# Eight-core conformer and windowed-attention decoder step on Trainium2: conv traffic, mix weights, row outputs, last row tile and third norm sums moved

**Profile.** The page is one execution under the profiler, slowest core; times in us unless marked ns, Lnnn a source line. Parts: engine busy times, 40 slices in busy tenths (PEclk is TensorE's granted clock), DMA queues, the critical chain, the costliest instruction groups (busy, mean ns, idle before and its releaser), DMA issues.

```text
span 1973.1 us, 26814 instructions; the slowest of 8 cores (1954.7 to 1973.1 us)
## 1 busy us (share of the span) xinstructions
PE 1914.1 (97%) x10223; PEld 951.2 (48%) x10223; DVE 643.8 (33%) x1032; ACT 400.1 (20%) x641; POOL 128.6 (7%) x135
## 2 busy tenths in 40 slices
PE   4889999999999999999999999999999999999997
PEld 3555545555665344444444444444444444444443
DVE  4334372333321222222243504234152341414026
ACT  4555244122233112211032000000000000000013
POOL 0100000000001010010000000000000000000000
PEclk8989999999999999999999999999999999999999
DMA  8986634433445897566868897775876578664503
GB/s 220 191 213 153 124 51 75 68 65 55 75 75 62 149 116 97 101 109 135 222 80 149 128 150 128 136 114 113 150 128 123 112 128 148 96 109 68 91 17 155
DMA packets 204873, 230.78 MB, mean 117 GB/s; under 512 B 5069, under 2 KB 184253, under 8 KB 199745
## 3 DMA queue, kind: packets, MB, share of 16 engines
q0 software_dynamic: 185904, 127.93, 48.9%
q1 hardware_dynamic: 17010, 56.67, 9.1%
q10 hardware_dynamic: 1824, 44.37, 7.6%
HBM read 339.37 MB, written 61.35 MB: 203 GB/s over the span
## 4 chain that ended last, share of the span: by engine, by line
PE 93%; DMA 4%; DVE 1%; ACT 1%; issue 1%; SPq 0%; POOL 0%; DVEq 0%; POOLq 0%; ACTq 0%
PE ps L202 93%; DMA bb<-w_pw 2%; DMA bW<-w_in 1%; DMA ubd<-bubb 1%; DVE bhb L202 1%; ACT bjunk L202 1%; DMA bxb<-xown 0%; DVE bxacc L202 0%; DVE bdgc L202 0%; ACT bstats L202 0%; SPq L223 0%; POOL bW L223 0%; DVE bu L202 0%; POOLq L236 0%; ACT L202 0%
## 5 line engine op out<-in xcount | busy, mean ns | idle before, releaser
L202 PE MATMUL ps<-bmixT,bHW 128*128 128x512 bf16 x2816 | 609.6, 379 | 0.0
L202 PEld LDWEIGHTS ps<-bmixT,bHW 128*128 128x128 bf16 x2816 | 275.5, 98 | 331.8
L202 PE MATMUL ps<-bhT,bW 128*128 128x512 bf16 (+2 forms) x1792 | 353.4, 358 | 5.3 <-DVE bubb L202 4.8
L202 PE MATMUL ps<-bW,bhT 128*128 128x512 bf16 x1568 | 355.0, 379 | 0.0
L202 PE MATMUL ps<-bHW,baq 128*128 128x512 bf16 x1408 | 305.5, 379 | 0.0
L202 PEld LDWEIGHTS ps<-bhT,bW 128*128 128x128 bf16 x1792 | 178.1, 100 | 171.9 <-issue 14.4
L202 PEld LDWEIGHTS ps<-bW,bhT 128*128 128x128 bf16 x1568 | 178.7, 117 | 138.7 <-issue 1.4
L202 DVE TENSOR_TENSOR bxacc<-ps,bxacc 128x512 f32<-128x512 f32 x320 | 220.3, 691 | 66.9 <-DVE bxacc L202 34.1
L202 DVE TENSOR_TENSOR baq<-ps,bsgb 128x512 bf16<-128x512 f32 x88 | 60.9, 692 | 542.4 <-PE ps L202 542.4
L202 PEld LDWEIGHTS ps<-bHW,baq 128*128 128x128 bf16 x1408 | 137.8, 98 | 166.1
L202 ACT ACTIVATE bsgb<-ps 128x512 f32<-128x512 f32 x88 | 52.7, 599 | 792.6 <-PE ps L202 760.8
(11 more groups left out here) (102 smaller groups left out, 974.9 us busy)
## 6 DMA issues: line engine op xcount, KB each, us to landing
bW<-w_in POOLq DMA_DIRECT2D x42, 1024.0 KB, 15.0
bHW<-w_gate POOLq DMA_DIRECT2D x22, 1024.0 KB, 10.9
bHW<-w_up POOLq DMA_DIRECT2D x22, 1024.0 KB, 17.1
bHW<-w_down POOLq DMA_DIRECT2D x22, 1024.0 KB, 15.0
bU<-ubd SPq DMA_DIRECT2D x32, 258.0 KB, 6.8
bxb<-xhalo SPq DMA_DIRECT2D x8, 1024.0 KB, 10.4
bxb<-xown SPq DMA_DIRECT2D x8, 1024.0 KB, 9.9
bxacc<-xown SPq DMA_DIRECT2D x8, 1024.0 KB, 18.0
```

The costliest lines, as they stand in the source:

```text
L202: self.q[eng].append(lambda e: getattr(e, meth)(*a, **kw).then_inc(s, 1))
```

**Timings so far.**

| what | before |
|---|---|
| median time | 1976.17 us |
| fastest run | 1973.55 us |
| profiled execution: its time / its span on core 1 | 1975.49 us / 1973.1 us |
| PE busy on core 1 | 1914.1 us (97%) |
| DVE, ACT, POOL busy | 643.8, 400.1, 128.6 us |
| weight and cache queue (software) | 127.93 MB, 48.9% of 16 engines' span |

**Task.**

```python
def decoder_layer(x, pos, u_past, attend, ...):
    h = rms_norm(x, g_mix)
    z = h @ w_in                        # (N, L, 10752)
    glu = z[..., :o1] + b_glu
    u = glu[..., :D_CONV] * jax.nn.sigmoid(glu[..., D_CONV:])
    q, k, v = ...                       # rope on q and k
    gate_conv = jax.nn.sigmoid(z[..., o4:o5])
    gate_attn = jax.nn.sigmoid(z[..., o5:])
    conv_out, new_conv = conv_branch(u, u_past, ...)   # 31 taps, layer norm, silu, @ w_pw
    o_att, new_k, new_v = attend(q, k, v)              # three dilated windows, mixed
    attn_out = o_att.reshape(N, L, ATT_OUT) @ w_o_att
    x = x + (gate_conv * conv_out + gate_attn * attn_out) @ w_out
    hf = rms_norm(x, g_ffn)
    x = x + (jax.nn.silu(hf @ w_gate) * (hf @ w_up)) @ w_down
    return x, new_conv, new_k, new_v
...
y_prompt = rms_norm(xp, g_final)
```

**Patch.** Role B: the read-back of a conv block is no longer issued inside GLU phase 0; `rows_out` runs in another place (two calls in a row, at the first step of a phase) and uses PSUM banks 6 and 7 in turn; the load of gate weights 2 is issued after the two `w2_load` calls instead of at the end of the last v pass. Role A: `stats_of(2)` runs one `mix` later, with one block of `ln_apply` moved ahead. Both roles: the last row tile is multiplied by `gbc` in a buffer of its own as its pieces arrive, and scaled by the row factor on ACT (two pieces) and DVE (two pieces).

```diff
@@ v_pass (all roles; keep is True for g == 2 of role B)
-        done(('p', O3 + 512 * g))
+        if not keep:
+            done(('p', O3 + 512 * g))
@@ rows_out
-        S.op('pe', lambda e: e.transpose(out=PS[6][0:NR, 0:128], in_=u2[n % 2][:, TGG[2][1] - NR:TGG[2][1]], identity=identf))
+        rk = PS[6 + n % 2] if H else PS[6]
+        S.op('pe', lambda e: e.transpose(out=rk[0:NR, 0:128], in_=u2[n % 2][:, TGG[2][1] - NR:TGG[2][1]], identity=identf))
...
-        S.op('act', lambda e: e.copy(out=rb_, in_=PS[6][0:NR, 0:128]))
+        S.op('act', lambda e: e.copy(out=rb_, in_=rk[0:NR, 0:128]))
@@ glu, phase 0 of role B
                     half(ph, ti, n4)
-                    give_back()
                     mm(ti, n4, 1, 6 + n4)
@@ snew (role A)
-            ks['hold'] = 2 if g else 0
+            ks['hold'] = 3 if g else 0
@@ vfetch (role A)
-... and have[bat[vs['load']][0]]:
+... and (have[bat[vs['load']][0]] or (have[0] and bat[vs['load']][1] is not None)):
@@ role B, GLU
-        def half(ph, ti, n4):
-            flush()
-
         def slot(ph, ti, n4):
+            if ti == 0 and (n4 == 0 or ph == 3):
+                flush()
+                flush()
             if n4 and (ph in (1, 2) or (ph == 0 and ti == 2)):
...
-        glu(pre, mid, slot, half)
+        glu(pre, mid, slot, nothing)
...
         def slot_q0(j):
-            if j < 2:
+            if j == 1:
+                flush()
                 flush()
@@ role B, before the mix
         w2_load(0)
         w2_load(1)
+        done(('p', O3 + 1024))
         gate(1)
@@ mix loop, role A
         if not H and it == 0:
+            ln_apply(1, range(3, 6))
+        if not H and it == 1:
             stats_of(2)
-            ln_apply(1, range(3, 5))
-        if not H and it == 1:
-            ln_apply(1, range(5, 8))
+            ln_apply(1, range(6, 8))
@@ end of the FFN, both roles
+    y7 = af(P, 2048, 'y7')
+    def col(ap, j):
+        return ap[:, 512 * j:512 * j + 512]
+    def gm(j):
+        S.op('dve', lambda e: e.tensor_tensor(out=col(y7, j), in0=col(xacc[7], j), in1=col(gbc, j), op=ALU.mult))
     def piece(j):
         late(7)(j)
         S.op('act', ... Square of piece j, accum_out=stt[:, 10 + j:11 + j])
+        if j == 0:
+            gm(0)
...
+    gm(1)
     S.op('dve', lambda e: e.tensor_reduce(out=stt[:, 7:8], in_=stt[:, 10:14], axis=AX.X, op=ALU.add))
     r7 = stat(stt[:, 7:8], 7)
-    for j in range(4):
-        x_ = xacc[7][:, 512 * j:512 * j + 512]
-        S.op('dve', lambda e: e.scalar_tensor_tensor(out=x_, in0=x_, scalar=r7, in1=gbc[:, 512 * j:512 * j + 512], op0=ALU.mult, op1=ALU.mult))
-        S.dma('sp' if j % 2 else 'act', io['y'][896:1024, 512 * j:512 * j + 512], x_)
+    gm(2)
+    for j in (0, 1):
+        S.op('act', lambda e: e.activation(out=col(y7, j), in_=col(y7, j), func=AF.Copy, scale=r7))
+        S.dma('act', col(io['y'][896:1024, :], j), col(y7, j))
+    S.op('dve', lambda e: e.scalar_tensor_tensor(out=col(y7, 3), in0=col(xacc[7], 3), scalar=r7, in1=col(gbc, 3), op0=ALU.mult, op1=ALU.mult))
+    S.dma('sp', col(io['y'][896:1024, :], 3), col(y7, 3))
+    S.op('dve', lambda e: e.tensor_scalar(out=col(y7, 2), in0=col(y7, 2), scalar1=r7, scalar2=None, op0=ALU.mult))
+    S.dma('sp', col(io['y'][896:1024, :], 2), col(y7, 2))
```

More of the change, by code:

```diff
@@ L636, in k_pass, with v_pass @@
         return pend
-    def v_pass(g, first, slot, mid=nothing):
+    def v_pass(g, first, slot, mid=nothing, keep=False):
         L = lidx[('p', O3 + 512 * g)]
@@ L1019, in vfetch @@
         def vfetch():
-            while vs['load'] < len(bat) and vs['load'] <= vs['mm'] + 5 and have[bat[vs['load']][0]]:
+            while vs['load'] < len(bat) and vs['load'] <= vs['mm'] + 5 and (have[bat[vs['load']][0]] or (have[0] and bat[vs['load']][1] is not None)):
                 g, ss, ii = bat[vs['load']]
@@ L1219, in emit_role @@
             tail = k_pass(g, tail, nothing)
-            tail = v_pass(g, tail, nothing)
+            tail = v_pass(g, tail, nothing, keep=g == 2)
     else:
```

**Predicted.** Role B was taken to set the time, its slowest core 16.7 us behind role A's; 4.8 + 5.6 + 3 + 1.3 = 14.7 us plus 4 for the clock left it near 1954 us, level with role A; predicted 1957, range 1951 to 1966.

**After the run.** Change in run time: -0.26%.

The changed kernel took 1969.99 us where the kernel before took 1976.01 us (medians of 14 runs each); the ratio is 0.9974, with a 95% interval of 0.9965 to 0.9983. By the ratio that is about 5 us, a small part of the 19 us that the prediction summed up. (In some executions of any of these kernels one die runs at a lower granted clock and the time is some per cent longer; these are in the medians and not in the ratios.)

The account below looks back on a forecast made before the run.

Parts of the forecast that it names:

- the 19 us that the prediction summed up: Whole kernel: 14.7 us from role B's waits and its end, plus 4 us of matmuls back at full clock.
- 14.7 us of waiting that were to go: Role B: 4.8 for ubb, 5.6 for hT, 3 at the first mix and 1.3 at the end, clock not counted.
- The wait for ubb: Role B, at 101 us: with block 0's read-back put off to phase 1, block 1's store leaves some 6 us earlier; 4.8 us.
- its way to lose: Block 0's read-back queues behind a 1 MB halo load on SyncE; a 20 us wait for the tap layout would give 1982 us.
- The waits for hT: Role B's row transposes wanting bank 6: the new place comes long after DVE's halo copy, saving 5.6 of 5.8 us.
- w_pw lands early: Role B's first mix: w_pw no longer queues behind 2 MB of gate weights; up to 4.6 us, counted 3 because of oT.
- 1.3 us at the end: Last row tile: four scalings, 2.74 us in all after the row factor, become two each on ACT and DVE; about 1.3 us.
- A few more us by the clock: Role B: the clock falls in slices with such gaps, so matmuls at full clock may come back; counted 4 us.
- Role A, about 1.3 us shorter: Role A, shorter at the end, would be level with role B's span near 1954 us, so more gain cannot show.

**Why the prediction was wrong.**

The prediction was 1957 us, with a range from 1951 to 1966; 1970 was measured. That role B sets the time, that its waits in the GLU phases and at the first mix are what the change acts on, and that the result is faster were right. Wrong was the step from "this wait goes" to "this time is saved". **The main cause: the waits went, but TensorE met others of nearly the same length right behind them.** Of 14.7 us of waiting that were to go, 1.5 went: as a mean of the four role B cores TensorE stood still (span less busy time) for 58.5 us before and for 57.0 us after. Two of the waits that took over are for DMAs, one for a read-back that the change itself delays, one for the broadcast denominators, which were late before it too. With the conv read-back issued ahead of the halo load, and the gate weights held until the denominators have landed, TensorE stood for 49.6 us (56.4 in the changed kernel beside it), role B's mean span fell from 1965.1 to 1955.0 us, and the time from 1969.64 to 1963.56 us.

Point by point, with what the means of the four role B cores show:

- *The wait for ubb, the buffer from which a GLU block is stored, should go: 4.8 us.* The wait went, the time did not: the second conv starts at 128.3 us where it started at 128.4. The read-back that was moved out of the way of the store went behind a halo load whose buffer is not free until 95.55 us. On core 1 it was issued 4.2 us later than before, and TensorE waited 5.07 us for it and then ran the conv at half clock (5.82 us for 3.68). With the read-back alone put back to its old place the second conv starts at 129.3 us: in the main a swap. With it issued ahead of the halo load it starts at 121.8 us. The prediction named this queue order as its way to lose, but priced it only as an accident of 20 us. The read-back had about as much slack as the wait that was removed, and so it had to be in the sum.
- *The waits for hT, the transposed halo rows, go, since the new place comes long after the copy: 5.6 us.* That the copy is over by then was false: on DVE it ended at 138.75 us in the changed kernel (core 1), and the row transposes still waited 0.98 us for it. Two new waits came up behind it: 1.86 us for a sigmoid on ACT, which comes after the norm's work and the copy of the two rows, and 1.81 us for the read-back of a later conv block. From the second to the seventh conv TensorE stood for 5.7 us before and 5.5 after. The stage still got 2.5 us shorter, nearly all of it at the clock (busy 83.7 to 81.3 us). With the two calls that write the rows out alone put back to their old place it lasts 88.7 us in place of 86.8, so 1.9 of the 2.5 us are due to the place.
- *w_pw lands early, and oT, the attention output that the mix needs too, is the next limit: 3 us.* The w_pw wait went, and oT was the next limit, as foreseen. From the first gate to the last matmul of the first mix it is 35.3 us where it was 37.6, so 2.4 of the 3 us came. But the pieces of oT come one by one, with three waits between four single matmuls, and the next 32 matmuls then ran at the lower clock: 9.0 us on the mean where they took 7.3, which gives 1.7 back. From the first gate to the second mix 0.7 us were left (44.6 to 43.9 us), less than this stage differs from run to run. The broadcast denominators took about as long before (medians of 9.1 to 11.2 us on the four cores) as after (10.0 to 12.3). With the weight load beside them held until they had landed the stage takes 37.6 us.
- *1.3 us at the end.* 0.8 us, from 11.0 to 10.1 us behind the last matmul. The mechanism was right; ACT's pieces take 0.72 us each and the second stands 0.55 us behind a DMA issue.
- *A few more us by the clock: 4.* Here the size was about right, and by luck, since it was counted for waits that were to go and did not: the same matmuls took 1912.7 us before and 1909.8 after, 2.9 us less (4.0 less in the repeat of the changed kernel). Up to the second conv and at the first mix the clock falls behind the new waits as it fell behind the old ones (0.50 is granted in the 5 us from 110 and from 650 us). Between the second and the seventh conv nearly the same waiting time comes in shorter pieces, 1.9 us at the longest where it was 2.9, and the granted clock is 1.00 where it was 0.96 to 0.98.
- *Role A, about 1.3 us shorter, would be level near 1954 us.* In the profiled executions it did not get shorter: core 6 went from 1956.4 to 1956.7 us. Over the executions of the kernel before and of the changed kernel that ran beside each other, role A's mean span went from 1958.5 to 1957.7 us; the difference of 0.8 us has a standard error of 0.5. On core 6, moving the norm sums took away a 5.6 us wait, but one for a conv read-back grew from 2.2 to 7.2 us and two waits of 1.8 us for ACT came up. That is seen in the traces and was not tried apart; why the read-back comes later there stays open (two 1 MB weight loads issued 4.6 and 6.1 us later overlap with it more).

The sum of what the stages show is 0.1 + 2.5 + 0.2 + 0.7 + 0.8 = 4.3 us on the mean of role B's spans (1971.1 to 1966.8), with 0.2 us between the GLU and the gates. Of the 14.7 us predicted without the clock, most of the missing part is the 4.7 us of ubb, the 3.1 us of hT and the 2.3 us of the mix; and of the 4.3 us that came, 2.9 are the clock.

The Trainium skill, "DMA: Bandwidth & Descriptors", section "Queues, rings and completion order", says that each DMA engine goes round the queues that have work, packet by packet. The traces agree that the queues share the engines: the broadcasts, on SyncE's queue, took 10.9 us beside the weight loads of GpSimd's queue and 6.6 us without the held one. That they take turns by packets no run here shows. The late issue of the read-back is another thing, and not of the DMA engines: it stood behind the halo load in its list.

The Trainium skill, "TensorE: Matmul & The Clock Gate", section "What's actually happening", gives 1.2 GHz for an idle TensorE and 2.4 GHz for a busy one; the granted 0.50 right after the waits is the lower of the two, and agrees.

**What to carry to other kernels.**

A wait that is taken away is worth its length only up to the slack of whatever comes next: before summing, follow each freed engine to its next input, and for a DMA read off three things, what stands ahead of it in the list of its issuing engine and for which buffer, when it is issued, and how long it takes beside what now runs at the same time. When a transfer is moved, list which others share its time; the weights moved here were issued at 626.7 us and first read near 692, while the broadcasts were needed at once. Where two roles run side by side, look at the slower role's margin first: here 10 us gained in role B bring the time down by 6.

**What the runs showed of the hardware that was not expected.**

- Short waits can cost more than their length: three waits in the mix, 3.3 us in all, were followed by 32 matmuls that took 2.3 us longer at the lower clock. With the read-back in its old place the same core met two of them, 2.0 us in all, and the 32 matmuls took 7.07 us.
- The same waiting time cost less in shorter pieces: between the second and the seventh conv TensorE stood for 5.7 us before and 5.5 after, the longest wait fell from 2.9 to 1.9 us, and the matmuls took 2.4 us less (the granted clock went from between 0.96 and 0.98 to 1.00).
- The conv read-back (258 KB a piece) landed 6.5 us after its issue before the change, and 14 to 16 us after it when the halo load and the second block's read-back were issued beside it, so a transfer that was issued 4.2 us later was there more than 10 us later. Why it was slower is not shown: put ahead of the halo load, which then came right behind it, it still took 14.4 us or more.
